# Differential attention: the turn of a finished output moved ahead of the next scores in TensorE's order

**Trace summary.** How to read it: one execution, slowest core, us unless ns; L and a number is a source line. 1 busy time by engine, 2 the same in 40 slices (tenths; PEclk the granted TensorE clock), 3 DMA queues, 4 the chain that set the end, 5 groups by cost and what they waited for, 6 DMA issues and landing times. The chain is left out here.

```text
span 2419.2 us, 33660 instructions
## 1 busy us (share of the span) xinstructions
PE 2236.9 (92%) x13793; PEld 2138.6 (88%) x13793; DVE 1133.1 (47%) x1559; ACT 779.5 (32%) x1323; POOL 162.4 (7%) x68
## 2 busy tenths in 40 slices
PE   6799969988996999999999999989999999998996
PEld 1799947987996999999999999988888888888995
DVE  2835196374112644454411122237777777774112
ACT  2421043214112321111222121125666666664111
POOL 0200000000102121211200000000000000000100
PEclk9899889898998999999999999999999999999997
DMA  6554154177222445555542264361444443305224
GB/s 275 206 168 162 60 200 162 60 256 275 80 96 96 148 117 157 173 146 147 132 128 101 83 236 145 118 222 56 163 166 166 166 146 124 144 5 210 102 74 176
DMA packets 124603, 353.62 MB, mean 146 GB/s; under 512 B 12624, under 2 KB 62928, under 8 KB 116304
## 3 DMA queue, kind: packets, MB, share of 16 engines
q1 hardware_dynamic: 123344, 347.41, 41.8%
q10 hardware_dynamic: 1152, 4.72, 0.5%
HBM read 237.23 MB, written 114.82 MB: 146 GB/s over the span
## 5 line engine op out<-in xcount | busy, mean ns | idle before, releaser
L516 PE MATMUL p_ps<-p_h_hi,p_w_hi 128*128 128x384 f32 x1536 | 351.7, 336 | 33.3 <-DVE p_h_lo L616 33.3
L516 PE MATMUL p_ps<-p_h_lo,p_w_hi 128*128 128x384 f32 x1536 | 350.5, 336 | 0.0
L516 PE MATMUL p_ps<-p_h_hi,p_w_lo 128*128 128x384 f32 x1536 | 350.1, 335 | 0.0
L516 PEld LDWEIGHTS p_ps<-p_h_hi,p_w_hi 128*128 128x128 f32 x1536 | 275.4, 189 | 36.6 <-issue 28.5
L516 PEld LDWEIGHTS p_ps<-p_h_lo,p_w_hi 128*128 128x128 f32 x1536 | 275.5, 189 | 0.0
L516 PEld LDWEIGHTS p_ps<-p_h_hi,p_w_lo 128*128 128x128 f32 x1536 | 275.2, 189 | 0.0
L1371 PE MATMUL o_ps<-o_y_hi,o_w_hi 128*128 128x384 f32 x768 | 176.9, 338 | 25.3 <-DVE o_w_lo L1425 23.6
L1677 PE MATMUL a_ps<-a_v_hi,a_at_hi 128*128 128x256 f32 x584 | 178.8, 306 | 10.6 <-DVE a_g L1847 9.3
L1726 ACT ACTIVATE a_e<-a_ps,a_nmax 128x1152 f32<-128x1152 f32 (+1 forms) x143 | 161.3, 1128 | 69.6 <-DVE a_nmax L1792 69.6
L1792 DVE TENSOR_REDUCE a_nmax<-a_ps 128x1 f32<-128x1152 f32 (+1 forms) x143 | 176.3, 1233 | 4.0 <-PE a_ps L1640 1.6
L1371 PE MATMUL o_ps<-o_y_lo,o_w_hi 128*128 128x384 f32 x768 | 175.8, 336 | 0.0
(11 more groups left out here) (223 smaller groups left out, 3877.9 us busy)
## 6 DMA issues: line engine op xcount, KB each, us to landing
p_w_raw<-w_in_dram SPq DMA_DIRECT2D x40, 1024.0 KB, 6.1
g_dram<-p_stage SPq DMA_DIRECT2D x32, 576.0 KB, 3.0
f_w_raw<-w_u_dram SPq DMA_DIRECT2D x32, 512.0 KB, 3.6
o_w_raw<-w_out_dram SPq DMA_DIRECT2D x32, 512.0 KB, 4.3
f_g<-g_dram SPq DMA_DIRECT2D x8, 1152.0 KB, 7.7
y_dram<-f_y SPq DMA_DIRECT2D x8, 1152.0 KB, 5.3
x_dram<-o_x_new SPq DMA_DIRECT2D x16, 576.0 KB, 5.1
q_hi_dram<-p_cut_hi SPq DMA_DIRECT2D x32, 288.0 KB, 4.4
```

The lines of the kernel that those rows point to most:

```text
L516: mm = pe.matmul(ps[:, 4 * b + c, 0:CH], a, x[:, c * CH:(c + 1) * CH], start=(d == 0 and j == 0), stop=(d == DT - 1 and j == 2))
```

**Timings so far.**

| what | value |
|---|---|
| time, median of 3 runs (lowest to highest) | 2426.21 us (2423.43 to 2427.76) |
| the profiled execution: its time, and its span | 2420.99 us, 2419.2 us |
| busy in the span: PE, DVE, ACT | 2236.9, 1133.1, 779.5 us |
| busy from 1760 to 1900 us, inside attention: PE, DVE, ACT | 131.71, 107.26, 92.36 of 140 us |
| granted clock of PE from 1760 to 1900 us | 1.00 |

**Reference program.**

```python
def diff_attend(q, k, v, lam):
    def block(qi):
        s = jnp.einsum('bqhcd,bkhcd->cbhqk', qi, k).astype(jnp.float32) * scale
        p = jax.nn.softmax(s, axis=-1)
        a = (p[0] - lam * p[1]).astype(v.dtype)
        return jnp.einsum('bhqk,bkhv->bqhv', a, v)
...
def diff_head_out(o, g, subln, lam_init, w_out):
    o = rms_norm(o, subln) * (1.0 - lam_init)
    return gated_out(o.reshape(b, n, D_INNER), g, w_out)
```

**Patch.** In TensorE's rotation `turn_o(back2)` stands directly behind the first turn of weights, ahead of `scores(ahead, 0)`, where it stood behind those scores. The order on the other engines, the semaphores and the instructions are as they were.

```diff
                 scores(now, 1)
                 turn(back, 0)
+                turn_o(back2)
                 scores(ahead, 0)
-                turn_o(back2)
                 turn(back, 1)
                 apply(back, 0)
                 turn(back, 2)
```

**Estimate beforehand.** TensorE has hardly a gap in steady attention steps, and a VectorE-ScalarE chain recurs as fast, 7.90 us. The new loop's terms make 8.24 us, 0.34 more in 56 steps, 19 us: 2446 us, range 2434 to 2459 us.

**After the run.** Change in run time: +0.66%.

| what | before | after |
|---|---|---|
| time, median (lowest to highest) | 2424.82 us (2422.87 to 2427.76) | 2440.57 us (2438.07 to 2445.09) |
| ratio to before, 95% interval | | 1.0066 (1.0047 to 1.0085) |
| profiled execution: time, span | 2420.99, 2419.2 us | 2445.09, 2443.3 us |
| attention: first score matmul to end of last gate | 1606.54 to 2180.00: 573.46 us | 1611.78 to 2203.50: 591.72 us |
| nine steps of attention (one head) | 69.33 us | 71.78 us |

The account below looks back on a forecast made before the run.

Parts of the forecast that it names:

- A stall at the new place: Attention, TensorE: moved output transposes would wait, as the normalised output ended at 1865.93 and the score matmuls began at 1865.64.
- The loop: Steady attention step: normalised output, output transposes, scores, second weight turn, copy, next normalised output; 8.24 us against 7.90.
- the 0.69 us from the second turn of weights to its copy on ScalarE: One term of the 8.24 us step: second turn of weights to its copy, 1867.51 to 1868.20.
- The other terms: Same step: about 0.05 us to the transposes, 0.21 transposes, 1.66 scores, 5.63 from copy to next normalised output's end.
- The count: Attention: of 72 steps, 56 away from the short context tile lose 0.34 us each, 19 us.
- Nothing given back by the gate: Value matmuls' gate wait, 22.0 us in 48 waits, is freed, but the stall replaces it; they start no earlier.
- The other side: Attention steps settle into another phase: no stall, gate wait of at most 22.0 us goes, about 2404 us; faster: chance 0.07.

**Why the prediction was right.**

The main cause of the 15.75 us is a wait that the change puts into a loop. The turn of the finished output was moved to a place that TensorE reaches before ScalarE has normalised that output; the scores, the turn of the weights, their copies, the exponential and the next normalisation all follow behind it, so a steady step of attention went from 7.90 to 8.19 us, three steps near the short context tile in each head from 7.59 to 7.79 us up to the same 8.19, and nine steps from 69.33 to 71.78 us. It is shown from both sides. With the turn moved only behind the first three score matmuls, where the output is ready, the kernel took 2425.11 us, no slower than before (ratio 0.9985 to 1.0006). With the output made ready 0.33 us sooner by leaving out a logarithm, the steady step in the changed order fell by the same 0.33 us to 7.86 us, and that in the old order not at all.

- **A stall at the new place.** Forecast because the output ended 0.29 us after the scores had begun there. It came: TensorE's matmuls have 0.21 us of idle time ahead of the turn in a steady step, with such waits in 71 of 72 steps. By starts, which are the safer numbers, the wait is 0.46 us: the turn starts 0.81 us behind the first turn of weights, and those four turns took 0.35 us by starts in the kernel before.
- **The loop, forecast as 8.24 us.** It measured 8.19 us. The term that was mis-sized is the 0.69 us from the second turn of weights to its copy on ScalarE; it measured 0.63 us. In the trace of before, ScalarE finished the exponential ahead of that copy at 1868.19, 0.01 us before the copy started, so the row may hold a little of ScalarE's own time. The other terms (the start of the output turn, that turn, the scores, and the way from the copy to the end of the next normalised output), forecast as 0.05, 0.21, 1.66 and 5.63 us, measured 0.06, 0.19, 1.67 and 5.64 us; the 0.05 us had been an estimate without a row behind it.
- **The count, 56 steps of 0.34 us, 19 us.** Seven of the nine steps of an undisturbed head run at 8.19 us, which is 56 in all. But only four of the seven had been at 7.90 us and rose by 0.29 us; the three near the context tile had been shorter and rose by 0.40 to 0.60 us, while one other step fell by 0.11 us. Seven steps of 0.34 us are 2.4 us a head, and 2.45 us were measured, so two wrong sizes made up for each other, which is luck. Attention took 18.26 us more in the two profiles; the medians differ by 15.75 us (11.4 to 20.6 us by the interval), against 20 us forecast.
- **Nothing given back by the gate.** Forecast: the wait of the value matmuls for the gate goes, but they start no earlier. The wait fell from 22.0 us in 48 waits to 5.7 us in two, and the first value matmul starts 3.02 us after the first turn of weights (1871.50 to 1874.52), against 2.90 us before (1865.29 to 1868.19). One wait was exchanged for another.
- **The other side, 2404 us, by a change of phase.** It did not come, and the run with the turn behind three score matmuls shows that the 22 us were not to be had in this way: there both waits are gone in the steady step, and the step is still 7.80 us. Another loop stands just behind, read from the trace of that run and cut by no run: the maximum of the second scores, its exponential, the copy of turned weights, their low part, and from there two ways to the next such maximum that end together. One goes over TensorE, through the last turn of weights, the value matmuls and the next second scores; the other over the maximum of the first scores, its exponential, the logarithm and the factor of the normalisation. With the logarithm left out in the changed order the second way was 0.33 us shorter, and yet the time from the low part to that maximum was 4.47 us in both (1872.69 to 1877.16, and 1874.91 to 1879.38), with VectorE idle for 0.29 us in wait for the scores in the second. So the way over TensorE alone is long enough.

The Trainium skill, "Perfetto Trace Analysis", section "Summary: the profiler window per engine type", says that ends of TensorE's instructions are estimates and that the time in which a semaphore spreads is not in the profile. The sums above go by starts on TensorE for that reason; the trace agrees as far as it shows it, with the turn 0.06 us behind the end of the output on ScalarE.

**What to carry to other kernels.**

Before moving an instruction ahead on a busy engine, compare the end of its input with the start of the instruction that now holds the place; if the input ends later, follow the chain from that place back to the same input one step on; where it is longer than the step was, its length is the new step. A wait that is seen in the rows is worth only the distance to the next loop: here 22 us of waits for the gate were worth 0.1 us a step. A place a few instructions later, where the input is just ready, avoids the stall.

**What the runs showed of the hardware.**

At a change of heads TensorE waits twice in the new order, and after this its clock sometimes fell. The timeline of the changed kernel, one such place:

```profile
1700.88 0.66 PE L1655 MATMUL a_ps<-ident,a_e 128*128 128x128 f32 x4 [1.26 <-DVE a_e L1826]
1702.62 0.53 PE L1688 MATMUL a_ps<-ident,a_on 128*128 128x128 f32 x2 [1.08 <-ACT a_on L1759]
1702.81 1.29 PE L1640 MATMUL a_ps<-a_k_hi,a_q_hi 128*128 128x384 f32 x3
1703.90 1.16 PE L1640 MATMUL a_ps<-a_k_lo,a_q_hi 128*128 128x384 f32 x3
1704.86 1.16 PE L1640 MATMUL a_ps<-a_k_hi,a_q_lo 128*128 128x384 f32 x3
```

The same kernel by stretches; the column behind the busy times and counts of the five engines is the granted clock:

```profile
1696.00:1702.50 6.50, 4.28 (x26) 3.71 (x24) 4.54 (x9) 3.99 (x10) 0.00 (x0) 1.00 0.50 162
1702.50:1706.00 3.50, 3.38 (x12) 3.29 (x13) 2.19 (x5) 1.85 (x4) 0.00 (x0) 0.55 0.98 330
1706.00:1710.00 4.00, 4.00 (x34) 3.83 (x33) 2.71 (x4) 1.57 (x3) 0.00 (x0) 0.97 1.01 381
```

Behind idle times of 1.26 and 1.08 us, with the four turns between them, the granted clock is 0.55 for 3.5 us, so most of that stretch ran at the lower of the two levels, 1.2 GHz: the groups of three matmuls start 1.09 and 0.96 us apart instead of 0.61 and 0.54, and the step took 9.75 us instead of 8.18.

In the changed kernel it happened at one of the seven changes of heads, though the waits were the same at all seven, and at four of seven with the logarithm left out in the new order (waits of 1.26 and 0.75 us). It also happened at one change of heads with the turn behind three score matmuls (1.27 and 0.55 us), and at four, and twice elsewhere, with the turn ahead of the weights' turn (2.9 us in one piece at the changes of heads). In the kernel before, which has at this place the first wait and 3.1 us later one of 0.65 us, it did not happen at any change of heads; but in its last head, behind waits of 1.05 and 0.77 us, the granted clock was 0.57 from 2168 to 2172 us and a step took 8.63 us. The changed kernel has the same two waits there (1.04 and 0.76 us), kept its clock at 1.00 and took 7.30 us. So the waits alone do not decide it, and what else does is not shown. How much of the changed kernel's time in its other runs goes to such stretches was not measured.

The Trainium skill, "TensorE: Matmul & The Clock Gate", section "What's actually happening", names the two levels, 1.2 and 2.4 GHz; the rows agree, with starts 1.8 times as far apart.
